# FFN1 operands in 2 KB chunks; second weights in pairs of strips during the last group, first gated values loaded and split there too

### What does this kernel compute?

```python
def swiglu(h, w_in, w_out):
    hu = h @ w_in
    a, u = hu[..., :D_FF], hu[..., D_FF:]            # D_FF = 2816
    return (jax.nn.silu(a) * u) @ w_out

def macaron_ffn(x, mod, base, g, w_in, w_out):
    h = adaln_norm(x, g, mod, base)
    return x + 0.5 * mod_vec(mod, base + 2) * swiglu(h, w_in, w_out)

x   = macaron_ffn(x,   mod_lat, 0, g_ffn1, w_ffn1_in, w_ffn1_out)   # 1024 tokens x 1024, fp32
ctx = macaron_ffn(ctx, mod_ctx, 0, g_ffn1, w_ffn1_in, w_ffn1_out)   # 256 tokens x 1024, fp32
# then the mixers (windowed attention, Fourier), a second macaron_ffn on x, the last RMSNorm
```

### What was edited?

- The fourteen operands (high and low parts of seven) are no longer pieces of 8 KB but four chunks of 2 KB each, placed so that each step of a group reads the memory of whole strips of `wr`.
- The 22 loads of `wr` signal in pairs (11 counters) instead of groups of four, four and three; they are issued after steps 1, 3, 4, 5, 6 and 7 of the last group instead of after 4 and 7.
- The loads of the first two units of gated values are issued ahead of them, and each waits only for the stores that it reads. Unit 0 is split before the last step of the last group, unit 1 has a fourth buffer, and the row copy of modulation vectors moves from the last group into the context part.
- The copy of four PSUM banks between products q = 0 and q = 1 is shared by ScalarE and VectorE, and starts while the last step of q = 0 runs.
- In the set-up, `d_f` lies in the chunks of its operand, with two waits more on VectorE, and one row copy of ScalarE comes earlier.

```diff
-        opH = [at(f"opH{o}", piece(2 * o), [P, 4, NT], R32) for o in range(7)]
-        opL = [at(f"opL{o}", piece(2 * o + 1), [P, 4, NT], R32) for o in range(7)]
+        def quarter(q, tiles):
+            return [(q * STEPS + i) * 2048 for i in tiles]
+        def later(p):
+            return [POOL + 8192 * p + 2048 * k for k in range(4)]
+        OP_HI = [quarter(0, (0, 1, 2, 3)), quarter(0, (4, 5, 6, 7)), quarter(0, (8, 9, 10)) + quarter(2, (0,)), quarter(2, (1, 2, 7, 8)),
+                 quarter(2, (3, 4, 5, 6)), quarter(2, (9, 10)) + quarter(3, (9, 10)), later(1)]
+        OP_LO = [quarter(1, (0, 1, 2, 3)), quarter(1, (4, 5, 6, 7)), quarter(1, (8, 9, 10)) + quarter(3, (0,)), quarter(3, (1, 2, 7, 8)),
+                 quarter(3, (3, 4, 5, 6)), later(0), later(2)]
...
-        G_AT = (ADA, GREG, GREG + 8192)
+        G_AT = (ADA, GREG, GREG + 8192, RAW + 8192)
...
+        def gated_slot(v):
+            return 3 if v == 1 else v % 3
...
             def w_load(n):
                 h, i = divmod(n, STEPS)
-                grp = (0, 0, 0, 0, 1, 1, 1, 1, 2, 2, 2)[i] + 3 * h
                 dst = wr[:, 2 * h:2 * h + 2, i, :]
-                sp.dma_start(dst, w1out[:, 2 * i + h, :].rearrange("p (z n) -> p z n", z=2)).then_inc(w_in[grp], 16)
+                sp.dma_start(dst, w1out[:, 2 * i + h, :].rearrange("p (z n) -> p z n", z=2)).then_inc(w_in[n // 2], 16)
...
+                if f == NF - 1:
+                    sp.wait_ge(lo_set, BLOCKS * (NF - 1))
+                    g_load(0)
+                    g_load(1)
+                    sp.wait_ge(used, BLOCKS * (NF - 1) + 1)
+                    for n in range(4):
+                        w_load(n)
...
-            sp.wait_ge(used, BLOCKS * (NF - 1) + 4)
-            for n in range(4):
-                w_load(n)
-            sp.wait_ge(lo_set, BLOCKS * (NF - 1))
-            sp.wait_ge(g_saved[0], 32 * STEPS)
-            g_load(0)
-            for n in range(4, STEPS):
-                w_load(n)
-            g_load(1)
-            sp.wait_ge(used, BLOCKS * (NF - 1) + 7)
-            for n in range(STEPS, STEPS + 4):
-                w_load(n)
+            for step, n0, n1 in ((3, 4, 8), (4, 8, 12), (5, 12, 14), (6, 14, 18), (7, 18, 22)):
+                sp.wait_ge(used, BLOCKS * (NF - 1) + step)
+                for n in range(n0, n1):
+                    w_load(n)
             g_save(NF - 1)
-            for n in range(STEPS + 4, 2 * STEPS):
-                w_load(n)
...
@@ ScalarE, splits of the second weights
-                        h, i = divmod(n, STEPS)
-                        act.wait_ge(w_in[min(i // 4, 2) + 3 * h], W_BEFORE + (64, 64, 48)[min(i // 4, 2)])
+                        act.wait_ge(w_in[n // 2], W_BEFORE[n // 2] + 32)
...
@@ ScalarE, units of gated values
                 elif v == 0:
                     act.wait_ge(late_set, 2 * (NMOD - NEARLY))
+                elif v == 1:
+                    act.wait_ge(lo_set, E2)
                 else:
                     act.wait_ge(g_saved[0], 32 * STEPS)
                     act.wait_ge(g_saved[1], 48 * STEPS)
                     for s, n in enumerate((STEPS, STEPS, 2 * STEPS)):
                         act.wait_ge(gs_saved[s], 16 * n)
...
                 blocks_to(b + 7 + RING_N)
                 if f == NF - 1:
-                    act.wait_ge(vec_turned, 1)
-                    act.activation(vec_row[:, :], ps[0:NVEC * KD, BANK_A, TURN_AT:TURN_AT + P], ACT.Copy).then_inc(vec_copied, 1)
+                    gated_hi(0)
...
+                if n == STEPS - 1:
+                    gated_hi(v + 2)
+                    act.wait_ge(ctx_added, KD)
+                    for tt in (0, 2):
+                        act.wait_ge(half_done, HALF_DONE_BEFORE + tt + 1)
+                        act.activation(ps[:, tt, :], ps[:, 4 + tt, :], ACT.Copy).then_inc(y_out, 1)
...
-                if q == 1 and i == 0:
-                    act.wait_ge(used, E2P + STEPS)
-                    act.wait_ge(ctx_added, KD)
-                    for tt in range(4):
-                        act.activation(ps[:, tt, :], ps[:, 4 + tt, :], ACT.Copy).then_inc(y_out, 1)
...
@@ VectorE
+                if f == NF - 1:
+                    gated_lo(0)
...
+                if n == STEPS - 1:
+                    gated_lo(v + 2)
+                    for tt in (1, 3):
+                        dve.wait_ge(*((half_done, HALF_DONE_BEFORE + 2) if tt == 1 else (used, E2P + STEPS)))
+                        dve.tensor_copy(ps[:, tt, :], ps[:, 4 + tt, :]).then_inc(y_copied, 1)
```

More of the change, by code:

```diff
@@ L193, in piece @@
             return p * 8192 if p < 11 else POOL + (p - 11) * 8192
-        opH = [at(f"opH{o}", piece(2 * o), [P, 4, NT], R32) for o in range(7)]
-        opL = [at(f"opL{o}", piece(2 * o + 1), [P, 4, NT], R32) for o in range(7)]
+        def quarter(q, tiles):
[6 more added lines that the diff above has]
+                 quarter(3, (3, 4, 5, 6)), later(0), later(2)]
+        opH = [[at(f"opH{o}_{k}", off, [P, NT], R32) for k, off in enumerate(OP_HI[o])] for o in range(7)]
+        opL = [[at(f"opL{o}_{k}", off, [P, NT], R32) for k, off in enumerate(OP_LO[o])] for o in range(7)]
         CREG = POOL + 24576
@@ L220, in build @@
         s1_f = at("s1_f", piece(9), [P, 4, NT])
-        d_f = at("d_f", piece(7), [P, 4, NT])
+        d_f = [at(f"d_f{k}", off, [P, NT]) for k, off in enumerate(OP_LO[S3])]
         n2_f = at("n2_f", ADA, [P, 4, NT])
@@ L238, in build @@
         x_half = [at(f"x_half{s}", RAW + 12288 + 2048 * s, [P, NT]) for s in range(2)]
-        G_AT = (ADA, GREG, GREG + 8192)
-        gH = [at(f"gH{s}", G_AT[s], [P, D], R32) for s in range(3)]
-        gL = [at(f"gL{s}", G_AT[s] + 4096, [P, D], R32) for s in range(3)]
+        G_AT = (ADA, GREG, GREG + 8192, RAW + 8192)
+        gH = [at(f"gH{s}", G_AT[s], [P, D], R32) for s in range(4)]
+        gL = [at(f"gL{s}", G_AT[s] + 4096, [P, D], R32) for s in range(4)]
         g_tmp = [at(f"g_tmp{s}", GREG + 16384 + 2048 * s, [P, NT]) for s in range(2)]
@@ L371, in build @@
         hi_set = sem("hi_set"); lo_set = sem("lo_set"); t_made = sem("t_made"); used = sem("used")
-        y_out = sem("y_out"); bias_out = sem("bias_out")
+        y_out = sem("y_out"); y_copied = sem("y_copied"); bias_out = sem("bias_out")
         silu_a = sem("silu_a"); silu2 = sem("silu2")
@@ L379, in build @@
         vec_set = sem("vec_set"); vec_turned = sem("vec_turned"); vec_copied = sem("vec_copied"); vec_saved = sem("vec_saved")
-        w_in, g_in, x_half_in, strip_in = wide_in[0:6], raw_in, late_in[0:2], x_tile_in + wide_in
-        W_BEFORE, G_BEFORE, HALF_BEFORE = 16 * NEARLY, 16 * NF, 4 * LATE_UNITS
-        STRIP_LOADS = [2, 2, 2] + [2 + LATE_UNITS // 4] * 2 + [NEARLY + n for n in (4, 4, 3, 4, 4, 3, 0, 0)]
+        w_in, g_in, x_half_in, strip_in = wide_in + x_tile_in[0:3], raw_in, late_in[0:2], x_tile_in + wide_in
+        W_BEFORE = [16 * NEARLY] * 8 + [32] * 3
+        G_BEFORE, HALF_BEFORE = 16 * NF, 4 * LATE_UNITS
+        half_done, HALF_DONE_BEFORE = a22_f, 4
+        STRIP_LOADS = [4, 4, 4] + [2 + LATE_UNITS // 4] * 2 + [NEARLY + 2] * 8
         g_hi_set = sem("g_hi_set"); g_lo_set = sem("g_lo_set")
@@ L567, in late_loads, with w_load, g_load, half_load @@
                         late_load(u)
+            w1out = chunks(T["w_ffn1_out"])
+            def w_load(n):
+                h, i = divmod(n, STEPS)
+                dst = wr[:, 2 * h:2 * h + 2, i, :]
+                sp.dma_start(dst, w1out[:, 2 * i + h, :].rearrange("p (z n) -> p z n", z=2)).then_inc(w_in[n // 2], 16)
+            def g_load(v):
+                if v >= 2:
+                    sp.wait_ge(g_lo_set, v - 1)
+                if v < G_CTX:
+                    n = unit_size(v) * CTX
+                    src = gc_scr[:, 4 * v * CTX:4 * v * CTX + n]
+                    last = min(4 * v + 3, NF - 1)
+                    sp.wait_ge(g_saved[0], 32 * min(last + 1, STEPS))
+                    if last >= STEPS:
+                        sp.wait_ge(g_saved[1], 48 * (last + 1 - STEPS))
+                else:
+                    q, w = divmod(v - G_CTX, G_PER)
+                    n = unit_size(v) * NT
+                    src = g_scr[q, :, 2 * w * NT:2 * w * NT + n]
+                sp.dma_start(g_raw[v % 2][:, 0:n], src).then_inc(g_in[v % 2], 16)
+            def half_load(n):
+                group, tt = divmod(n, 4)
+                t, h = ((4 + tt, 1), (4 + tt, 0), (tt, 1), (tt, 0))[group]
+                if n >= 2:
+                    sp.wait_ge(x_added, n - 1)
+                sp.dma_start(x_half[n % 2][:, :], T["x"][t * P:(t + 1) * P, h * NT:(h + 1) * NT]).then_inc(x_half_in[n % 2], 16)
             for f in range(NF):
@@ L587, in _ @@
                 late_loads(f, 2, 8)
-            w1out = chunks(T["w_ffn1_out"])
-            def w_load(n):
-                h, i = divmod(n, STEPS)
-                grp = (0, 0, 0, 0, 1, 1, 1, 1, 2, 2, 2)[i] + 3 * h
-                dst = wr[:, 2 * h:2 * h + 2, i, :]
```

(103 more changed lines are left out.)

### Where does the old version spend its time?

The page is one execution under the profiler, slowest core; times in us unless marked ns, Lnnn a source line. Parts: engine busy times, 40 slices in busy tenths (PEclk is TensorE's granted clock), DMA queues, the critical chain, the costliest instruction groups (busy, mean ns, idle before and its releaser), DMA issues.

```text
span 1380.9 us, 16823 instructions; the slowest of 8 cores (1369.8 to 1380.9 us)
## 1 busy us (share of the span) xinstructions
PE 1282.4 (93%) x6432; PEld 1090.5 (79%) x6432; DVE 874.9 (63%) x1270; ACT 568.1 (41%) x910; POOL 47.9 (3%) x34
## 2 busy tenths in 40 slices
PE   5869999999999999999957999999997797987997
PEld 4358888888888888888857987888886696875886
DVE  2685665655656566666433575775656937788876
ACT  4643232222322233222223433333446426667665
POOL 0000000000000000000000000111011400000000
PEclk9978888888888998999978988888899898998888
DMA  8713334323343345544296122433412642449994
GB/s 264 231 31 111 103 108 142 118 80 114 101 138 117 111 148 160 173 141 138 65 315 200 54 85 72 125 116 115 130 39 79 199 136 92 121 156 316 321 318 170
DMA packets 129811, 198.58 MB, mean 144 GB/s; under 512 B 8486, under 2 KB 64932, under 8 KB 129476
## 3 DMA queue, kind: packets, MB, share of 16 engines
q1 hardware_dynamic: 129460, 196.90, 46.4%
q0 software_dynamic: 272, 0.61, 0.2%
HBM read 172.82 MB, written 24.66 MB: 143 GB/s over the span
## 4 chain that ended last, share of the span: by engine, by line
PE 79%; DVE 8%; DMA 6%; ACT 3%; issue 2%; SPq 1%; DVEq 0%; ACTq 0%
PE ps L728 24%; PE ps L729 24%; PE ps L730 24%; DMA strip<-in_w_ffn_out_dram 4%; DVE wlo L1927 3%; PE ps L724 1%; PE ps L792 1%; PE ps L736 1%; PE ps L1043 1%; ACT whi L1394 1%; DMA g_scr<-gs 1%; DMA wr<-in_w_ffn_out_dram 1%; DVE opL L1637 1%; SPq L597 1%; DMA x_in<-in_x_dram 0%
## 5 line engine op out<-in xcount | busy, mean ns | idle before, releaser
L728 PE MATMUL ps<-opH,wH 128*128 128x512 f32 x616 | 261.5, 425 | 7.0 <-issue 7.0
L729 PE MATMUL ps<-opL,wH 128*128 128x512 f32 x616 | 259.8, 422 | 0.0
L730 PE MATMUL ps<-opH,wL 128*128 128x512 f32 x616 | 259.4, 421 | 0.0
L1927 DVE TENSOR_TENSOR wlo<-strip,whi 128x1024 fp32r<-128x1024 f32 x118 | 151.1, 1310 | 31.1 <-ACT whi L1394 30.4
L1615 DVE TENSOR_TENSOR wL<-wr,wH 128x512 fp32r<-128x512 f32 x121 | 85.7, 713 | 110.5 <-ACT wH L1224 110.0
L728 PEld LDWEIGHTS ps<-opH,wH 128*128 128x128 f32 x616 | 128.0, 208 | 32.3 <-issue 7.2
L730 PEld LDWEIGHTS ps<-opH,wL 128*128 128x128 f32 x616 | 128.2, 208 | 28.5
L1224 ACT ACTIVATE wH<-wr 128x512 fp32r<-128x512 f32 x121 | 75.6, 630 | 179.2 <-PE ps L730 156.4
L729 PEld LDWEIGHTS ps<-opL,wH 128*128 128x128 f32 x616 | 128.3, 208 | 24.9
L1394 ACT ACTIVATE whi<-strip 128x1024 fp32r<-128x1024 f32 x118 | 123.3, 1056 | 54.0 <-PE ps L730 27.0
L728 PE MATMUL ps<-wH,gH 128*128 128x512 f32 x308 | 127.9, 415 | 3.0 <-ACT ps L1373 3.0
(11 more groups left out here) (317 smaller groups left out, 2363.1 us busy)
## 6 DMA issues: line engine op xcount, KB each, us to landing
late_w<-in_w_ada_dram SPq DMA_DIRECT2D x112, 256.0 KB, 4.8
strip<-in_w_ffn_in_dram SPq DMA_DIRECT2D x44, 512.0 KB, 14.2
g_raw<-g_scr SPq DMA_DIRECT2D x35, 512.0 KB, 3.6
strip<-in_w_in_dram SPq DMA_DIRECT2D x32, 512.0 KB, 5.0
ra<-in_w_ffn_in_dram SPq DMA_DIRECT2D x22, 512.0 KB, 6.2
ru<-in_w_ffn_in_dram SPq DMA_DIRECT2D x22, 512.0 KB, 7.6
g_scr<-gs SPq DMA_DIRECT2D x44, 256.0 KB, 6.6
wr<-in_w_ffn_out_dram SPq DMA_DIRECT2D x22, 512.0 KB, 10.9
```

The costliest lines, as they stand in the source:

```text
L728: pe.matmul(out, lh, rh, start=start, stop=False, skip_group_check=shared)
L729: pe.matmul(out, lh, rl, start=False, stop=False, skip_group_check=shared)
L730: return pe.matmul(out, ll, rh, start=False, stop=stop, skip_group_check=shared)
L1927: dve.tensor_tensor(slo[split_of(p)[0]][:, :], strip[raw_of(p)[0]][:, :], shi[split_of(p)[0]][:, :].bitcast(F32), ALU.subtract).then_inc(s ...
```

### How long did it take before?

| | |
|---|---|
| median of three runs | 1385.88 us (1385.54 to 1444.27) |
| profiled execution | 1382.95 us; span of its slowest core 1380.9 us |
| spans of the eight cores | 1369.8 to 1380.9 us |
| TensorE / VectorE / ScalarE / GpSimd busy | 93% / 63% / 41% / 3% |
| mean granted TensorE clock, per core | 0.891 to 0.898 |
| loads of the second weights (`wr`) | 22 x 512 KB, median 10.9 us from issue to landing |
| DMA traffic | 198.58 MB, mean 144 GB/s |

### What did the forecast say?

TensorE, busy nearly all the time where the change acts, was taken as bound by its own waits: 24 us of waits + 6 for the clock - 6 of losses = 24 us off 1385.9, predicting 1361 us, range 1353 to 1371.

### What happened to the run time?

The edit saved 1.4% of the run time.

| | before | after |
|---|---|---|
| median | 1386.96 us (10 runs) | 1366.59 us (9 runs, 1363.02 to 1370.36) |
| ratio, with its 95% interval | | 0.9863 (0.9843 to 0.9882) |
| profiled: slowest core's span | 1380.9 us | 1369.4 us |
| profiled: mean of the eight spans | 1376.7 us | 1357.7 us |
| TensorE busy, slowest core | 1282.4 us | 1284.8 us |

The kernel is 1.4% faster, about 19 to 20 us; the forecast was 1361 us with a range of 1353 to 1371. Runs in which the cores of one die or both took several per cent longer at a lower clock (one of the ten before, and a few in the experiments, among them two of the four of the changed kernel) are left out of every ratio and of the times of the experiments.

The account below looks back on a forecast made before the run.

Parts of the forecast that it names:

- Which waits stand where the change acts: TensorE's waits of 7.7, 6.4 and 7.2 us at the seam and 3.0 us at the copy, 24.3 us, all on the path.
- The eleven pairs land ahead of use: Second weights at the seam: at the measured 280 to 340 GB/s, the paired loads should arrive before they are needed.
- Three us for new short waits: Loss of 3 us set against the gain, for instance for unit two's buffer, whose old contents must still be stored.
- Six us back from the clock: TensorE at half clock after each long wait, put at about 2 us each, 6 in all, to be regained.
- three lost in longer unbroken work: Loss of 3 us set against the gain, for a lower TensorE clock in longer unbroken work.
- The slower side: each pair takes 11.4 us: Pairs crowd with the stores; six such pairs cost 34 us, giving about 1390 us; slower by over 2% had chance 0.04.

### Why was the prediction right, and which term was mis-sized?

The main cause of the gain is that TensorE has work while the DMA engines carry the second weights. Before, it was busy for 31.4 of the 50 us in which they were full; after, for 49.2 of 54.4, at the same 300 GB/s. The loads of the second weights (22 strips of 512 KB) begin three steps earlier in the last group and come in time for it, and two units of gated values, of which one used to wait for the last product and the other for every store, are split while the rest of the weights is still coming in. From the last group but one to the middle of the second multiplication this took 162.7 us before and 150.1 after, 12.6 us less on the mean of the cores. The part after it took 5.3 us less, all of it where partial sums are copied between two products, which VectorE and ScalarE now share. With 1.2 us ahead of the seam that is the 19.0 us by which the mean span fell (1376.7 to 1357.7); the timed ratio is 0.9863.

- **Which waits stand where the change acts.** The forecast named four, 24.3 us in all, and their causes. Right: all four are gone. With the weights loaded late again, the wait of the last group was back with 1.4 to 4.2 us; with unit 1 held until every store had landed, it was waited for 16.0 to 19.3 us, in place of unit 2; with the copy on ScalarE alone after the last step, 3.1 us were back. The 6.4 us for unit 0 came back where several parts were undone together; its early split was never undone alone.
- **The eleven pairs land ahead of use.** Right for TensorE, which waited for none. ScalarE waited 5.9 us for the first pair.
- **Three us for new short waits, with the buffer of unit 2 as the instance.** This is the mis-sized term. The place was right, the size and the reason were not: 8.4 us on the slowest core, 5.8 to 8.6 over the eight. The forecast had unit 2 wait for the stores of the buffer's old contents. These had landed by 732.4, and unit 2's own load landed at 737.1: it was issued at 722.27, behind 22 strips, the last six stores and 1 MB of the context's `x`, and split at 737.09. With the stores and that load ahead of the last eight strips, same bytes, unit 2 was ready 15.6 us sooner, the wait fell from 9.4 to 12.5 us down to 1.7 to 3.5, and the kernel took 0.975 of the time of the kernel before, where the changed one took 0.985. The Trainium skill, "DMA: Bandwidth & Descriptors", section "Queues, rings and completion order", says that each of the 16 engines takes descriptors in the order of its ring. The trace agrees: from the first strip to unit 2 all loads and stores landed in the order in which they were issued, and unit 2 was split 14.8 us after its issue, where the 35 loads of the same size for the later units took 3.6 us (median) to land.
- **Six us back from the clock, three lost in longer unbroken work.** The sizes were near, the count of the falls was not. By the spacing of the matmuls (an estimate) the three falls of the clock behind the long waits had cost the slowest core 1.7, 2.4 and 2.1 us. Unit 2's wait brought a new one of 2.4, so that 3.8 us came back and not 6. The seam shrank by 12.9 us there, just what its waits shrank by (21.3 to 8.4), so some 4 us were lost again in unbroken work, with a granted clock of 0.81 in the 25 us before unit 2's wait. On another chip the clock in the same place was 1.00. The copy's wait of 3 us, for which no fall had been reckoned, had one: in the kernel before, matmuls started every 0.43 us behind it instead of 0.23, for some 3.5 us. Over the eight cores the waits shrank by 16.5 us and the spans by 19.0; that the 2.5 us between them are near the forecast's net of 3 is luck, as 1.2 of them lie ahead of the seam and part of the others at the copy, where the sum had nothing. The Trainium skill, "TensorE: Matmul & The Clock Gate", section "What's actually happening", has an idle TensorE at 1.2 GHz, half of 2.4. The trace agrees, with a granted clock of 0.50 after each of the three long waits of the kernel before, and after unit 2's.
- **The slower side: each pair takes 11.4 us.** It did not happen. A strip took longer to land (median 13.9 us from issue, 10.9 before), but strips land one behind another, so that the rate stayed at 300 GB/s. The price named with it does not add up either: 34 us set against the 24 saved give some 1396 us, and not 1390.

The sum was 24 us and the measurement gave 19 to 20. The missing 4 to 5 us are, by their size, unit 2's wait (7.5 us on the mean of the cores, 8.4 on the slowest, instead of 3). With the pairs and the early weights alone the ratio to before was 0.9943, some 7.6 us: TensorE still waited 6.4 us for unit 0 and 7.3 to 10.6 for unit 1. Taken out of the whole change, the early weights cost 5.1 us, so no run shows that they need the early units. Unit 0's early split does need unit 1's: with unit 1 waiting for every store, unit 1 was split 60.6 us after the last turn but one where unit 0 was early, and 61.0 where it was late. With one part undone at a time the timed ratios (0.9863 to 0.9865, against 0.9848) do not tell the parts apart; the traces do, one execution each: up to the split of unit 20 they are longer by 5.1 us for the weights, 7.1 for unit 1 and 4.9 for the copy, 17.1 in all, where the whole change gave 17.9 (on the chip of the forecast). Not isolated are the pairs and the new places of the operands.

### What carries over to other kernels?

Where one queue carries everything at a seam and is full, ask of each wait which load is needed next, and not only how early loads begin: moving 11.5 MB forward put a small load, needed sooner, at the end of the line. Put the loads in the order of their first use, stores that free a buffer included. And count a wait of 3 us on TensorE as more than itself where it is followed by matmuls at half clock.

### What had not been expected of the hardware

- Issuing took longer with more loads outstanding: one load of 512 KB took the sync engine 0.66 us (median) before and 1.41 after, and 18 of them 28.24 us, so that what stood behind them was issued later. In two batches, with the last stores and unit 2 between them, ten took 15.54 us and eight 10.50, 1.55 and 1.31 each against 1.57. That the number outstanding is the cause was not isolated.
- A wait of 3 us at the copy was followed by half clock on most cores and not on all: on six of eight in the kernel before, on all eight with the copy put back, on six with the early weights alone. The same was seen after a shorter one: where the wait for unit 3 was 2.0 us, one core went to half clock 0.3 us after it, for some 3 us, and another not at all.
- Chips granted the same kernel different clocks: 0.89 on the first, 0.97 on the two of the experiments, with 1387 and 1330 us. The wait for unit 2 was 5.8 to 8.6 us on the first and 9.4 to 12.5 on one of the others, but unit 2 was split 66.7 and 65.2 us into the same stretch.
